# The second block of a two-block transformer kernel, computed one token tile at a time with the weights as the streamed operand

### Which function is being tuned?

```python
def reference(x, c, ..., norm_final_g_2):
    x = first_block(x, c, w_ada, ..., peer_keys, peer_u, peer_v, g_final)   # ends in peer_ffn and rms_norm(x, g_final)
    return second_block(x, p_2, norm_mix_g_2, w_in_2, ..., norm_final_g_2)

def peer_ffn(...):                      # of the first block, per token: 8 heads x 16 experts
    u = peer_u[expert]; act = gelu(sum(h * u)); out = sum(gate * act * peer_v[expert])

def second_block(x, p, ...):
    h = rms_norm(x, norm_mix_g)
    za_u, za_v, q, k, v, g_a, g_b = split(h @ w_in)                 # 1024 x 7168
    y_a = gelu(za_u) * (tril(w_s) layer_norm(gelu(za_v)) + b_s)     # per chunk of 128 tokens
    y_b = moba_attention(q, k, v, rel_bias)                         # 16 heads, causal here
    x = x + (sigmoid(g_a) * y_a + sigmoid(g_b) * y_b) @ w_out       # 1024 x 1024
    x = x + square(relu(rms_norm(x) @ w_ff1)) @ w_ff2               # 1024 x 4096, 4096 x 1024
    x = x + sigmoid(rms_norm(x) @ w_ple_gate) * (p @ w_ple_proj)
    return rms_norm(x, norm_final_g)
```

### What does the change do?

The stages of the second block and their loops go. Its residual stream is kept with tokens on partitions (`x_tok`), its weights are laid out as 138 quarters of 512 KB (256 rows by 512 columns; 29 groups, `GROUPS`), and a quarter is two matmuls: 128 tokens, transposed, are stationary, and 512 columns of the weights stream. The block is a function `second_block(t, step)` on PE, ACT and DVE, called for one tile of tokens. For tile 0 `step` is `gather_step`, which does one of the 128 steps of phases 8 to 15; for tile 1 it does nothing. So the 138 quarters are loaded twice, as `w0` and as `w1`. The six first steps (`LEAD`) come before the first quarter. The rotating slots 8 to 11 carry both the queries and `w0`; `w1` uses all 12 slots, from `v_used` 256 on. Results of a group are taken off on ACT and DVE one group later (`taken`, `added`), and transposes, scores, softmax products and mixing sit between quarters on PE (`pieces`). Norms become per-token sums on ACT (`accum_out`). ACT issues the loads of the gain rows and the stores, and waits for the store of a tile before it goes on. On DVE `residual` is two 512-wide products and one 1024-wide sum into `x_tok` (then `x_sum`), `normed` a reciprocal and one 1024-wide product (then `x_mid`). Tables of the second block (`rel0`, `pT`, `bsT`, gains) are loaded in phase 5; `rel1` (2 MB) behind the last gather.

```diff
+GROUPS = [("v0", 4), ("v1", 4), ("bq0", 4), ("bk0", 4), ("bq1", 4), ("bk1", 4), ("va0", 4), ("va1", 4), ("u0", 4), ("u1", 4),
+          ("ga0", 4), ("ga1", 4), ("gb0", 4), ("gb1", 4), ("plp", 2), ("wo0", 4), ("wo1", 4)]
+GROUPS += [(f"ff1{g}", 4) for g in range(8)] + [("ff20", 16), ("ff21", 16), ("ple0", 4), ("ple1", 4)]
...
+for n in range(LEAD + QUARTERS):
+    if n >= LEAD:
+        FIRST.append(("w0", n - LEAD))
+    if n // TOPK + NH + 3 < NU and n % TOPK in (5, 7):
+        FIRST.append((f"q{n // TOPK + NH + 3}", n % TOPK // 7))
+ALONE = len(FIRST)
+FIRST += [("w1", n) for n in range(QUARTERS)]
...
# PE
+            def quarter(t, n, bank, left, first, last, name):
+                w = tile((f"w{t}", n)).rearrange("p c n -> p (c n)").rearrange("p (c n) -> p c n", n=512)
+                for c in range(2):
+                    m = mm(bank, left[c], w[:, c, :], start=first and c == 0, stop=last and c == 1)
...
+            def pieces(t, w, q):
...
+                elif at in ((5, 1), (6, 1), (7, 1), (8, 1)):
+                    second_scores(t, w - 5)
+                elif at in ((6, 2), (7, 3), (8, 3), (9, 3)):
+                    second_probs(t, w - 6)
...
+                elif at in ((16, 2), (16, 3)):
+                    half = q - 2
+                    pe.wait_ge(x_out2, 2 * t + half + 1)
+                    turn(t, ("x5", t, half), halves(x_tok[:, t, :], half))
...
+                elif at in ((26, 14), (26, 15)):
+                    half = q - 14
+                    pe.wait_ge(x_ff2, 2 * t + half + 1)
+                    turn(t, ("x6", t, half), halves(x_tok[:, t, :], half))
+            def second_block(t, step):
+                for n in range(3):
+                    step()
+                for half in range(2):
+                    if half == 0:
+                        pe.wait_ge(x_mid, t + 1)
+                    turn(t, ("x4", t, half), halves(x_tok[:, t, :], half))
+                for n in range(3):
+                    step()
+                for w, (name, count) in enumerate(GROUPS):
...
+                    for q in range(count):
...
+                            quarter(t, number, bank, stationary, q == 0, q == count - 1, (name, t))
+                        step()
+                        pieces(t, w, q)
+            def gather_step():
+
+                for phase, k in steps:
+                    beside(phase, k)
+                    accumulate(phase, k)
+                    break
+            second_block(0, gather_step)
+            second_block(1, no_step)
# SP
+            first_tiles(FIRST.index(("q9", 0)), ALONE + 4)
+            eng.wait_ge(v_used, NU * TOPK)
+            eng.wait_ge(u_used, NU * TOPK)
+            eng.dma_start(rel1.rearrange("p a b -> p (a b)"), A["rel1"]).then_inc(rel1_in, 16)
+            first_tiles(ALONE + 4, len(FIRST))
# ACT
+            def second_block(t, step):
+                act.wait_ge(x_sum, t + 1)
+                square_sum(t, x_tok[:, t, :], sgu_u, X3_SQ).then_inc(st.tick(), 1)
+                own()
+                root(X3_SQ, X3_ROOT, root_3, eps)
...
+                for w, (name, count) in enumerate(GROUPS):
+                    for q in range(count):
+                        taken(t, w, q)
+                        step()
+                ple_tanh(t, 1)
+                act.wait_ge(x_ple, t + 1)
+                square_sum(t, x_tok[:, t, :], h_a.rearrange("p c t -> p (c t)"), X7_SQ).then_inc(st.tick(), 1)
+                own()
+                root(X7_SQ, X7_ROOT, root_7, eps)
+                for half in range(2):
+                    act.wait_ge(o_ready, 2 * t + half + 1)
+                    act.dma_start(out[0, tile_tok(t), half * 512:(half + 1) * 512], half_of(o_tok, half)).then_inc(out_done, 16)
...
+                act.wait_ge(out_done, 32 * (t + 1))
# DVE
+            def second_block(t, step):
+                residual(t)
+                for n in range(2):
+                    step()
+                normed(t)
...
+                for w, (name, count) in enumerate(GROUPS):
+                    for q in range(count):
+                        added(t, w, q)
+                        step()
```

More of the change, by code:

```diff
@@ L604, in query @@
                 t, h = divmod(u, NH)
[L605 to L606 removed]
+                name = (f"q{u}", half)
+                bank = claim_m(name) if u < NH + 3 else claim("SA", name)
+                w = tile(name)
                 for c in range(KC):
@@ L792, in beside @@
                         scores(phase + 3)
-            for phase in range(-1, NU):
+            for phase in range(-1, NH):
                 for k in range(TOPK):
@@ L1382, in _, with square_sum @@
-            for phase in range(-1, NU):
-                for k in range(TOPK):
+            for phase in range(-1, NH):
+                for k in range(TOPK):
+                    beside(phase, k)
+                    if k == 0:
+                        gate_expo(phase + 1)
+                    if phase >= 0:
+                        diagonal(phase, k)
+                gelu_tanh(phase + 1)
+            def square_sum(t, src, junk, at, done_after=None):
+                m = F(junk, src, ACT.Square, accum_out=col2[:, at:at + 1])
+                return m
@@ L1384, in _, with gather_step @@
+            steps = iter([(phase, k) for phase in range(NH, NU) for k in range(TOPK)])
+            def gather_step():
+                for phase, k in steps:
                     beside(phase, k)
@@ L1403, in read @@
-            def read(bank, stage, k, i=0):
-                return free[bank], prior(bank, stage, k, i) + 1
-            def norm(n, updated):
-                F(warm[:, n:n + 1], eps[:, :], ACT.Sqrt)
-                for c in range(KC if updated is not None else 0):
-                    act.wait_ge(*updated(c))
-                    F(tmp[:, c, :], xT[:, c, :], ACT.Square).then_inc(sq2_ready, 1)
-                take("SA", f"norm{n}", 0)
-                F(rt[:, :], ps["SA"][:, 0:T], ACT.Sqrt, bias=eps[:, :], scale=1.0 / D).then_inc(free["SA"], 1)
@@ L1494, in _, with no_step @@
-            norm(7, None)
-            for g in range(2):
-                take("T0", "final", g)
-                F(o_rows[:, 0, g * 512:(g + 1) * 512], ps["T0"], ACT.Copy).then_inc(free["T0"], 1)
+                    diagonal(phase, k)
+                    if k == TOPK - 1 and phase + 1 < NU:
+                        gelu_tanh(phase + 1)
+                    break
+            def no_step():
+                pass
+            second_block(0, gather_step)
+            for _ in range(NU * TOPK):
+                gather_step()
@@ L1902, in beside @@
                         route_index(u)
-            for phase in range(-1, NU - 1):
+            for phase in range(-1, NH):
                 for k in range(TOPK):
@@ new lines, in _, with gather_step, no_step @@
+            steps = iter([(phase, k) for phase in range(NH, NU) for k in range(TOPK)])
+            def gather_step():
+                for phase, k in steps:
+                    beside(phase, k)
+                    if phase + 1 < NU:
+                        dot(phase + 1, k)
+                        if k == TOPK - 1:
+                            weights(phase + 1)
+                    break
+            def no_step():
+                pass
+            second_block(0, gather_step)
+            for _ in range(NU * TOPK):
+                gather_step()
```

1175 lines of the change are left out of this document (612 added, 563 removed).

### What does the profiler show before the change?

One profiled execution on the slowest core, in us unless ns is written; L12 is line 12 of the kernel. 1 busy time (PEld: TensorE's weight loads), 2 busy tenths in 40 slices (PEclk: granted clock), 3 DMA queues, 4 the chain that ended last, 5 costly groups with the idle time before them and its releaser, 6 DMA issues.

```text
span 1606.3 us, 17770 instructions
## 1 busy us (share of the span) xinstructions
PE 1406.3 (88%) x6100; PEld 986.7 (61%) x6100; DVE 737.0 (46%) x1887; ACT 314.5 (20%) x829; POOL 548.4 (34%) x530
## 2 busy tenths in 40 slices
PE   7999999488888878778888876889999999999987
PEld 6767789344444533334334322387888888888876
DVE  4125333777666546667767774143433321110023
ACT  1231112422211121113111111133322211100002
POOL 0000000477776556777777777500000000000000
PEclk8999999689999989999999999999999999999999
DMA  9845444799999999999999999855333234434421
GB/s 393 316 170 197 193 161 144 255 347 409 380 409 408 409 410 409 405 409 407 403 407 409 392 397 362 304 184 173 129 123 128 101 105 134 153 131 157 155 95 65
DMA packets 115265, 431.25 MB, mean 268 GB/s; under 512 B 13056, under 2 KB 14976, under 8 KB 113280
## 3 DMA queue, kind: packets, MB, share of 16 engines
q0 software_dynamic: 75456, 293.63, 46.7%
q1 hardware_dynamic: 39744, 136.79, 24.0%
HBM read 429.33 MB, written 1.05 MB: 268 GB/s over the span
## 4 chain that ended last, share of the span: by engine, by line
PE 57%; DMA 19%; POOL 10%; DVE 6%; issue 5%; ACT 2%; DVEq 0%; ACTq 0%; POOLq 0%
PE ps_M L829 19%; DMA arena<-in_peer_u,arena 10%; DMA ring<-in_peer_v,arena 9%; PE ps_M L390 7%; PE ps_M L910 7%; POOL ring L1078 5%; PE ps_T L632 5%; POOL arena L1065 5%; PE ps_T L633 4%; PE ps_M L841 4%; PE ps_M L400 2%; DVE tmp L1728 2%; PE ps_S L411 1%; PE ps_M L610 1%; PE ps_M L582 1%
## 5 line engine op out<-in xcount | busy, mean ns | idle before, releaser
L632 PE MATMUL ps_T<-ring,arena 128*128 128x512 f32 x512 | 283.9, 637 | 119.7 <-DMA ring<-in_peer_v,arena 74.9
L1065 POOL DMA_INDIRECT arena<-in_peer_u,arena x256 | 259.6, 1014 | 188.7 <-DVE arena L1717 86.6
L1078 POOL DMA_INDIRECT ring<-in_peer_v,arena x256 | 281.8, 1101 | 100.1 <-issue 55.8
L829 PE MATMUL ps_M<-hT,ring 128*128 128x256 f32 x1280 | 285.5, 382 | 8.2 <-DVE hT L1924 6.1
L633 PE MATMUL ps_T<-ring,arena 128*128 128x512 f32 x512 | 272.7, 615 | 0.0
L829 PEld LDWEIGHTS ps_M<-hT,ring 128*128 128x128 f32 x1280 | 243.1, 192 | 42.4 <-issue 10.0
L632 PEld LDWEIGHTS ps_T<-ring,arena 128*128 128x128 f32 x512 | 84.9, 195 | 260.3 <-issue 170.2
L1728 DVE SCALAR_TENSOR_TENSOR tmp<-arena 128x1024 f32<-128x1024 f32 x128 | 156.6, 1223 | 118.5 <-DMA arena<-in_peer_u,arena 116.6
L1728 DVE SCALAR_TENSOR_TENSOR tmp<-arena,merged 128x1024 f32<-128x1024 f32 x128 | 156.5, 1223 | 107.4 <-DMA arena<-in_peer_u,arena 106.1
L633 PEld LDWEIGHTS ps_T<-ring,arena 128*128 128x128 f32 x512 | 100.9, 197 | 129.2 <-issue 129.2
L390 PE MATMUL ps_M<-hT,ring 128*128 128x256 f32 x576 | 129.1, 384 | 1.3 <-ACT hT L1227 1.3
(11 more groups left out here) (270 smaller groups left out, 1249.3 us busy)
## 6 DMA issues: line engine op xcount, KB each, us to landing
ring<-in_w_in SPq DMA_DIRECT2D x102, 512.0 KB, 3.5
ring<-in_w_ff SPq DMA_DIRECT2D x64, 512.0 KB, 3.4
arena<-in_w_ada POOLq DMA_DIRECT2D x12, 2048.0 KB, 10.9
ring<-in_w_pq SPq DMA_DIRECT2D x32, 512.0 KB, 6.7
ring<-in_w_out SPq DMA_DIRECT2D x24, 512.0 KB, 3.3
ring<-in_w_br SPq DMA_DIRECT2D x16, 384.0 KB, 5.4
arena<-in_peer_u,arena POOLq DMA_INDIRECT x256, 8.6
ring<-in_peer_v,arena POOLq DMA_INDIRECT x256, 8.0
```

The costliest lines, as they stand in the source:

```text
L632: low = mm(twin[:, 0:512], dg[:, n % 8, :], v_ring[n % VR][:, 0:512], start=first, stop=last)
L829: m = mm(ps[bank][:, 0:T], w[:, c, :], rhs, start=c == lo, stop=c == hi - 1)
L1065: pool.indirect_dma_start(u_ring[:, n % UR, :], None, A["peer_u"][0], bass.IndirectOffsetOnAxis(ap=expert[:, u % 3, k:k + 1], axis=0))\
L1078: pool.indirect_dma_start(v_ring[n % VR], None, A["peer_v"][0], bass.IndirectOffsetOnAxis(ap=expert[:, u % 3, k:k + 1], axis=0))\
```

### What were the times without the change?

| | us |
|---|---|
| median of 3 runs (lowest, highest) | 1608.67 (1605.88, 1610.12) |
| the profiled execution, its own time | 1608.94 |
| its span, first to last instruction | 1606.3 |
| busy PE, DVE, POOL, ACT | 1406.3, 737.0, 548.4, 314.5 |
| moved by DMA | 431.25 MB |

### What happened to the run time?

New time over old: 0.9562, so faster.

The changed kernel takes **1538.49 us** (median of 8 runs, 1535.66 to 1541.69) against 1608.58 us for the kernel before (8 runs in the same comparison, 1605.88 to 1613.41). The ratio is 0.9562, 95% interval 0.9549 to 0.9576: faster by 70 us where 52 were forecast. The profiled execution is 1534.3 us with a span of 1532.4. The time lies in the predicted range (1528 to 1616) but outside the forecast's own (1542 to 1582); it is nearest to rival 5, full overlap without friction, at 1536.

A forecast was written before the change was run, and what follows sets the result against it. Loads bound the gather part, PE's own time the second block. 714.1 + 455 + 55 + 28.9 + 15.4 + 3.3 + 266.3 + 6 + 10 = 1554; with 2.6 outside the span, less 0.3, 1556 us; range 1528 to 1616.

The forecast's parts named there:

- rival 5: Whole kernel: PE and loads overlap fully, no friction, loads at 412 GB/s; 1536 us, chance 0.12.
- some 92 us of PE were free beside the gathers: Phases 8 to 15 before the change: about 92 of 331 us of PE are free, all that can be won.
- Loads still end last, but by 5% only: Phases 8 to 14: loads need 443 us at 405 GB/s, PE 421 us including its late start.
- The friction of 12 us: Phases 8 to 14: 12 us added, 4 where pieces crowd and 8 for seven phase ends; could be 0 or 40.
- The rate: Phases 8 to 14: 179.3 MB loaded at 405 GB/s, the middle of the gather part's slices, taking 443 us.
- Rival 2: Gather part: three streams disturb one another, loads fall to 362 GB/s and take 495 us; 1608 us in all, chance 0.04.
- rival 1: Group borders beside gathers: lock step of PE, ACT, DVE costs more than loads; 1634 us at 3 us each, chance 0.15 including no overlap.
- rival 3: Weight loads beside the gathers: four rotating slots starve PE if landings are slow; 1674 us at 18 us landing, chance 0.05.
- Between the tiles: From tile 0's last quarter to tile 1's start: PE idles 15.4 us, 12.7 of operations plus fourteen hand-overs at 0.2.
- 3.3 us for a slow clock afterwards: Start of tile 1: PE starts slowly after the pause, 3.3 us added.
- Tile 1: Tile 1 alone, after the pause: 266.3 us of PE work, 28 pieces making 16.8 of it, plus 6 us of waits and crumbs.
- Rival 4: Tile 1: four softmax rounds and four gelus each stop PE by 4 us, +32 us; 1588 us, chance 0.12.

The follow-up runs named there:

- e1: Changed kernel with its layout kept, but all 128 gather steps run before tile 0's first weight quarter: 1606.92 us, ratio 0.999 to the kernel before.
- e3: Changed kernel with only the first of the two matmuls of each tile 0 weight quarter, all loads unchanged: 1514.54 us.
- e2: Changed kernel with each weight tile of tile 0 loaded by half only, PE's instructions unchanged: 1519.99 us.
- e8: Changed kernel with eight extra ACT copies at each of tile 0's group borders, behind the group's result and ahead of PE's next diagonal: 1624.86 us.
- e7: Changed kernel with two rotating slots instead of four for the query tiles and tile 0's weights: 1635.61 us.

### Why was the prediction right, and where it was off?

- **What bounds the kernel, and what can be won.** Right: some 92 us of PE were free beside the gathers, the change takes no work from PE, and e1 shows that without the overlap nothing is won. Of the 92 us, 70 came through: up to the end of phase 15 PE still idles 18 us (495.7 us from the start of tile 0's sum, 477.3 busy), and behind it PE idles 32, against 29 in the second block before (561 us, 532 busy). The pause between the tiles is new, but those between the old stages are gone.
- **"Loads still end last, but by 5% only."** Right, on both sides: for phases 8 to 14 loads need 438 us (e3) and PE 425 from the mark (e2); to the gathers' end PE takes 477.0 where the sum had 476, against 492.8 with both: 3.3%. That the sum met PE's time to 1 us is in part luck: it counts from 1.5 us ahead of the mark, its 22 pieces are some 3.7 us too long (see tile 1), and it holds nothing for the slow clock behind the long wait at the start (0.66 from 717 to 725 us).
- **The friction of 12 us** is the term that was most off. It was nil: with and without half of PE's quarters phase 14 ends at 438.1 and 437.7 us. A pause of PE cost nothing here while loads went on. The prediction said this ("DMA goes on during such a wait as long as rings have room") and then charged for it nevertheless.
- **The rate.** I took 405 GB/s, the middle of the slices of before. The stage ran at 409: why some slices of the kernel before lie below that is not shown, since its DMA share was 1.01 at 397 GB/s too. With 179.3 MB that is 5 us. Friction and rate together are 17 us, of which 13.3 show: the stage of 441.7 us has 4.0 at its edges that the 437.7 between mark and last dot product don't hold, 1.5 ahead of the mark and 2.5 behind the last dot product, where phase 15's gates and diagonal are made. Rival 2's rate of 362 GB/s is refuted by the 408 of the first stage above. The Trainium skill's figure of 358 GB/s ("DMA: Bandwidth & Descriptors", section Bandwidth), which the prediction set beside it, is there what each core gets while both cores of a memory domain stream. This kernel runs on one core, so the 408 doesn't test that figure; the prediction did well to go by its rows.
- **The lock step (rival 1)** was rightly held unlikely. The break-even point was put at 2.0 us per border beyond the cover; in e8, 2.83 us at the border shown above, with the clock's part, bring the kernel to 1624.86, behind the kernel before.
- **The slots (rival 3)**: the working of the prediction, 2.2 us a tile, is right; e7 confirms it at two slots.
- **Between the tiles** the chain was forecast at 15.4 us, and 20.4 was measured. The store was taken at 2.0 us, from the earlier trace rows, where nothing else was loaded; behind SP's burst it took 7.5. `g_final` wasn't in the sum at all. The prediction said that the 16 us of loads were "hidden by this very idle time"; by the times above they were not only hidden there, they lengthened it. The 3.3 us for a slow clock afterwards mostly didn't come: tile 1's first 43.6 us ran at 0.98, which is some 1 us; PE's eight transposes, inside the 20.4, were slow too (1.12 us for four).
- **Tile 1**: 266.5 us where 272.3 were forecast (266.3 of instructions and 6 of waits and crumbs). The term that was off is the pieces. The prediction took a piece of four transposes at the length of its record, 0.60 us, but the next matmul begins 0.44 us after it (872.56 to 873.00 in the lines of e8; 0.43 throughout tile 1). For 28 pieces that is some 4.7 us, and two of them fall into the pause. The 6 us were about right: 2.1 us of the stage from 1300 on are not PE's, some 1 us is the slow clock before it, and the rest is not told apart. Rival 4 is refuted by the same row.
- **Phase 15 and the end** were within 1 us, the 16 quarters within 2.1.

So the direction, the bound and the mechanism were right, and the miss of 17.5 us is mostly a sum of cautious terms: friction (12) without a row that asked for it, a rate below the best slices (5), and pieces read too long (5). The pause, 5 us longer than forecast, worked against them.

### What carries over to other kernels?

Here two resources were each nearly full, and the larger of the two sums was the time, with nothing to add for the hand-overs until a wait was longer than its cover (e8); so look for such a wait by its place before charging for all of them. Take the price of a short instruction from the distance to the start of the next one, not from the length of its record. Take the landing time of a transfer from rows of the same stage, under the same load: a median over the whole run was off by 1.4 times for the weight tiles (e7), and a store with nothing else in flight by almost 4. Where a chain stands alone between two parts that keep PE busy, its loads and its head can go beside the part before it, and then the order of the queue decides whether PE finds its weights.

### What did the runs show of the hardware?

- Three streams of loads together (two of gathers and one of weights) hold 409 GB/s for ten slices on end (383 us), about as much as SP's queue reached alone (412). No slice of the gather part in any of these kernels is above 410.
- At that rate a gathered row lands 21.4 to 21.7 us after its issue, as a median from 718 to 1149 us: what is in flight queues. With the two slots of e7, at 349 GB/s, the rows of the same stage are 7.8 and 8.2 us. A long landing is here a sign of a full queue and not of a slow transfer.
- The pause of 18.67 us between the tiles brought the granted clock to 0.63 for the stretch, and the records of the first four transposes behind it took 1.12 us where they take 0.60 elsewhere; after 5.30 us (e8) a pair of matmuls took 2.07 instead of 1.02 us.
